# Triangular inverses and VectorE's work in a DeltaNet block: VectorE's steps dealt anew, beta as an exponent's bias, triangles joined by predicated copy, level one without transposes, ring loads apart

### What does this kernel compute?

```python
h = rmsnorm(x, norm1_w); proj = h @ w_in                 # x: 1 x 1024 x 1024, float32
q, k, v = split(silu(causal_dwconv(proj[q, k, v], w)))   # 4 taps, 4 heads of 128
q = l2norm(q) * 128 ** -0.5; k = l2norm(k)
beta = sigmoid(b); g = -exp(a_log) * softplus(a + dt_bias)
# per head, in chunks: gamma = exp(G_i - G_j) for i >= j
a_mat = where(strict, (k @ k.T) * beta * gamma, 0) + I
u, w = triangular_solve(a_mat, [v * beta, k * beta * exp(G)])
for each chunk:                                          # the chain of states
    v_new = u - w @ S
    o = (q * exp(G)) @ S + ((q @ k.T) * gamma) @ v_new
    S = S * exp(G_last) + (k * exp(G_last - G)).T @ v_new
o_a = rmsnorm(o, onorm_w) * silu(z); o_b = multiscale_pool(proj[pool])
x = x + concat(o_a, o_b) @ w_out
up = causal_dwconv(rmsnorm(x, norm2_w) @ w_up, w3) + b   # 2 * 2816 columns
x = x + (silu(gate) * val) @ w_down; return rmsnorm(x, final_norm_w)
```

### What was edited?

- The convolution taps of the next head move to earlier levels and, on VectorE, behind the chain's step of each level. The key preparation (sumsq_k, decay, decay_win, kk) is one or two level steps earlier, sumsq_q one later, and VectorE's part of kk stands after the chain step numbered 11.
- Beta was multiplied into the decays by GpSimd, from a masked table that it also made. Now the logarithm of beta, with a floor of 1e-37, is the bias of ScalarE's exponentials, which become eight of 128 columns instead of two of 512.
- VectorE joined the two triangles of the key products by an addition; now by a copy predicated on a mask.
- At level one the left operand was TensorE's transpose of the first inverse, masked. Now four VectorE operations build it straight from the array "start", and the two transposes are gone.
- VectorE's and ScalarE's first steps of the next head (first_operands, first_inverse) move from the step "uw" ahead to "x0T", and x0T has projection units behind it. The masked diagonals for the last level move from level5c to level6a.
- The five ring loads, which stood behind slabs 13 to 17, stand behind 13, 15, 17, 19 and 19.

```diff
-PREP_AT = {"level3c": "sumsq_k", "level4a": "decay", "level4c": "decay_win", "level5a": "kk", "level5c": "sumsq_q"}
+PREP_AT = {"level3a": "sumsq_k", "level3c": "decay", "level4a": "decay_win", "level4c": "kk", "level6a": "sumsq_q"}
...
 FILL = (
-    (10, 10, 10, 10, 12, 8, 10, 8, 10, 6, 4, 6),
-    (10, 10, 10, 10, 12, 8, 10, 8, 10, 6, 4, 6),
-    (10, 10, 10, 8, 10, 4, 8, 6, 8, 6, 2, 6),
-    (6, 6, 6, 6, 4, 4, 0, 0, 0, 0, 0, 0),
+    (10, 10, 10, 10, 10, 8, 10, 8, 8, 6, 4, 4, 6),
+    (10, 10, 10, 10, 10, 8, 10, 8, 8, 6, 4, 4, 6),
+    (10, 10, 10, 10, 10, 6, 8, 6, 6, 4, 2, 3, 3),
+    (6, 6, 6, 6, 4, 4, 0, 0, 0, 0, 0, 0, 0),
 )
...
-TAPS = {"level2a": "kk", "level2c": "k", "level3a": "k", "level4a": "vv", "level4c": "qq", "level5a": "vvqq"}
-SILU_K_AT, SILU_QV_AT = "level3a", "level5a"
+TAPS = {"level1a": "kk", "level1c": "k", "level2a": "k", "level3c": "v", "level4a": "vqq", "level4c": "vqq", "level5a": "v"}
+SILU_K_AT, SILU_QV_AT = "level2a", "level5a"
+COUPLING_AT = CHAIN_STEPS[11]
...
-STEPS += [("x0T", None), ("uw", None)]
+STEPS += [("x0T", len(LEVEL_STEPS)), ("uw", None)]
...
-                if n >= FIRST_FFN_BEHIND and n - FIRST_FFN_BEHIND < RING:
-                    sp.wait_ge(S["dense_done"], last_use(SPLIT_SLABS[-1]))
-                    ffn(n - FIRST_FFN_BEHIND)
+                for g, behind in enumerate(RING_BEHIND):
+                    if behind == n:
+                        sp.wait_ge(S["dense_done"], last_use(SPLIT_SLABS[-1]))
+                        ffn(g)
...
                     pool_.wait_ge(S["decay_mm"], h)
+                    pool_.wait_ge(S["y0_evac"], 2 * h)
...
-            def masked_beta(h):
-                pool_.wait_ge(S["sc_dve"], 6)
-                pool_.wait_ge(S["consts_done"], 4)
-                if h:
-                    pool_.wait_ge(S["gamb_done"], h)
-                for odd in range(2):
-                    pool_.tensor_tensor(b3(beta_m[:, halfc(odd)]), bc(even_odd(beta[:, h, :])[:, odd, :], P),
-                                        bm(m_strict[:, odd, :], TT // 2), ALU.mult).then_inc(S["beta_m_done"], 1)
...
             def decays(h):
-                pool_.wait_ge(S["gam_exp"], 2 * (h + 1))
-                pool_.wait_ge(S["beta_m_done"], 2 * (h + 1))
-                for n in range(PIECES):
-                    c = piece(n)
-                    last = pool_.tensor_tensor(gam[:, c], gam[:, c], beta_m[:, c], ALU.mult)
-                last.then_inc(S["gamb_done"], 1)
...
+            act.wait_ge(S["beta_floor"], 1)
+            act.activation(lnb[:, :, :], lnb[:, :, :], ACT.Ln).then_inc(S["lnb_done"], 1)
...
+                    act.wait_ge(S["lnb_done"], 1)
                     for half in range(2):
-                        act.activation(gam[:, halfc(half)], bank(PREP_BANKS[half]), ACT.Exp).then_inc(S["gam_exp"], 1)
+                        for b in range(TT // 2):
+                            last = act.activation(gam[:, halfc(half)][:, blk(b)], bank(PREP_BANKS[half])[:, blk(b)], ACT.Exp,
+                                                  bias=lnb[:, h, 2 * b + half:2 * b + half + 1])
+                        last.then_inc(S["gam_exp"], 1)
...
+                    elif step == "x0T" and h + 1 < HEADS:
+                        first_inverse(h + 1)
...
-                        if h + 1 < HEADS:
-                            first_inverse(h + 1)
...
+            dve.tensor_scalar(lnb[:, :, :], beta[:, :, :], 1e-37, None, ALU.max).then_inc(S["beta_floor"], 1)
...
                 elif step == "kk":
-                    dve.wait_ge(S["gamb_done"], h + 1)
+                    dve.wait_ge(S["gam_exp"], 2 * (h + 1))
...
-                    dve.tensor_tensor(lmat[:, :], lmat[:, :], gam[:, halfc(1)], ALU.add).then_inc(S["l_done"], 1)
+                    dve.wait_ge(S["consts_done"], 3)
+                    dve.copy_predicated(b3(lmat[:, :]), bm(m_above[:, :].bitcast(I16), TT // 2), b3(gam[:, halfc(1)]))\
+                       .then_inc(S["l_done"], 1)
...
             def transposed_operand(h, lv):
-                dve.wait_ge(S["xt_mm"], LEVELS * h + lv)
+                dve.wait_ge(S["xt_mm"], (LEVELS - 1) * h + lv - 1)
...
@@ -1139,6 +1134,13 @@
                     dve.tensor_tensor(c3(inv_rhs[own_half(p), :]), b3(bank(7)[own_half(p)])[:, :, own_half(p)],
                                       bm4(m_own[:, 0, :], own_half(p)), ALU.mult).then_inc(S["rhs_done"], 1)
+                for t in range(2):
+                    for q in range(2):
+                        src = start[own_half(q), :].rearrange("p (a t n) -> p a t n", t=2, n=P)[:, :, t, own_half(q)]
+                        dst = inv_lhs[own_half(t), :].rearrange("p (a q n) -> p a q n", q=2, n=CH)[:, :, q, :]
+                        mask = m_own[own_half(q), 0, :].unsqueeze(1).to_broadcast([CH, 2, CH])
+                        last = dve.tensor_tensor(dst, src, mask, ALU.mult)
+                last.then_inc(S["lhs_done"], 1)
...
                         if step.endswith("a"):
-                            transposed_operand(h, lv)
+                            if lv > 1:
+                                transposed_operand(h, lv)
+                            if lv == LEVELS:
+                                final_diagonals(h)
...
-                            if lv == LEVELS - 1:
-                                final_diagonals(h)
...
                         if step == "level6a" and h + 1 < HEADS:
                             x0(h + 1)
-                        if h + 1 < HEADS:
-                            conv_taps(dve, h + 1, TAPS.get(step, ""), taken)
+                        due = TAPS.get(step, "")
+                    elif step == "x0T" and h + 1 < HEADS:
+                        first_operands(h + 1)
                     elif step == "uw":
                         dve.wait_ge(S["fin_mm"], 2 * h + 1)
                         dve.tensor_copy(fin_lhs[:, quarter(0)], bank(4)[:, quarter(0)]).then_inc(S["fin_dve"], 1)
                         if h + 1 < HEADS:
-                            first_operands(h + 1)
                             prep(h + 1, "queries")
                         dve.wait_ge(S["m_mm"], 3 * h + 2)
...
                             dve.wait_ge(S["o_mm"], h)
                         dve.tensor_copy(parity(m_k, 0)[:, 0:2, :], b3(bank(3)[:, 0:2 * P])).then_inc(S["m_evac_dve"], 1)
-                    elif step in CHAIN_STEPS and h:
-                        chain(h - 1, step)
-                    elif step in PREP and h + 1 < HEADS:
+                    elif step in CHAIN_STEPS:
+                        if h:
+                            chain(h - 1, step)
+                        if step == COUPLING_AT and h + 1 < HEADS:
+                            prep(h + 1, "kk")
+                        if step != "chain0":
+                            if h + 1 < HEADS:
+                                conv_taps(dve, h + 1, due, taken)
+                            due = ""
+                    elif step in PREP and step != "kk" and h + 1 < HEADS:
                         prep(h + 1, step)
                 evacuate_to(PASS_END[h + 1])
...
             def transpose_inverses(h, lv):
-                if lv > 1:
-                    pe.wait_ge(S["y_upd"], (LEVELS - 1) * h + lv - 1)
-                else:
-                    pe.wait_ge(S["y0_evac"], 2 * (h + 1))
+                pe.wait_ge(S["y_upd"], (LEVELS - 1) * h + lv - 1)
...
-                        pe.wait_ge(S["lhs_done"], LEVELS * h + 1)
...
-                        transpose_inverses(h, lv)
+                        if lv > 1:
+                            transpose_inverses(h, lv)
                         pe.wait_ge(S["rhs_done"], rhs_count(h, lv))
                         level_sums(h, lv)
...
-FIRST_FFN_BEHIND = 13
+RING_BEHIND = (13, 15, 17, 19, 19)
```

More of the change, by code:

```diff
@@ L188, in block_program @@
         fin_lhs = sb("fin_lhs", [P, HALF])
-        beta_m = sb("beta_m", [P, SEQ])
+        shifts = sb("shifts", [P, (LEVELS + 1) * P])
         gam = sb("gam", [P, SEQ])
@@ L238, in block_program @@
         m_tri = sb("m_tri", [P, 2, CH], BF16)
-        m_strict = sb("m_strict", [P, 2, P], BF16)
+        m_above = sb("m_above", [P, P], BF16)
+        lnb = sb("lnb", [P, HEADS, TT])
         m_ge = sb("m_ge", [P, P], BF16)
         col_i, row_i, xor_i = (start[:, n * P:(n + 1) * P].bitcast(I32) for n in range(3))
-        shift_i = beta_m[:, 0:(LEVELS + 1) * P].bitcast(I32).rearrange("p (l n) -> p l n", n=P)
+        shift_i = shifts[:, :].bitcast(I32).rearrange("p (l n) -> p l n", n=P)
         wba = t1[:, 0:KT * 8].rearrange("p (k n) -> p k n", k=KT)
@@ L299, in block_program @@
             sumsq_mm lnk lnq rk_done rq_done kn_done qn_done right_done decay_mm decay_win_mm gam_exp gwin_exp
-            gamb_done gti_done kk_mm l_done b0_done x0_done v_T_mm vb_done k_T_mm kd_done
-            qk_mm aqk_done qg_done x0T_mm y0_evac s_mm t1_evac xt_mm rhs_done lhs_done own_set own_done tri_done fin_dve fin_mm fin_act beta_tabs beta_m_done y_mm y_upd
```

(9 more changed lines are left out.)

### Where does the old version spend its time?

How to read it: one execution, slowest core, us unless ns; L and a number is a source line. 1 busy time by engine, 2 the same in 40 slices (tenths; PEclk the granted TensorE clock), 3 DMA queues, 4 the chain that set the end, 5 groups by cost and what they waited for, 6 DMA issues and landing times.

```text
span 427.7 us, 7393 instructions; the slowest of 8 cores (419.0 to 427.7 us)
## 1 busy us (share of the span) xinstructions
PE 380.0 (89%) x2922; PEld 324.0 (76%) x2922; DVE 242.0 (57%) x509; ACT 173.5 (41%) x301; POOL 150.7 (35%) x157
## 2 busy tenths in 40 slices
PE   0799997989789997799869898989999999999994
PEld 0557865767567776677759786988999999999993
DVE  5997997676836659547664546424433333333333
ACT  3873365155430545204442242314444443334444
POOL 9323356722609028500210051002444334444340
PEclk9999999999889999899997999999888888888897
DMA  7931101007500021000399821500798777877101
GB/s 205 307 123 51 50 2 34 16 2 214 181 0 2 2 98 51 0 2 2 87 302 306 306 85 51 198 0 2 233 310 279 261 262 280 286 271 259 72 0 50
DMA packets 13170, 56.02 MB, mean 131 GB/s; under 512 B 1744, under 2 KB 3024, under 8 KB 10064
## 3 DMA queue, kind: packets, MB, share of 16 engines
q1 hardware_dynamic: 12848, 55.40, 38.8%
q10 hardware_dynamic: 288, 0.16, 0.3%
HBM read 55.03 MB, written 0.52 MB: 130 GB/s over the span
## 4 chain that ended last, share of the span: by engine, by line
PE 68%; DVE 12%; issue 7%; ACT 5%; DMA 5%; POOL 2%; SPq 0%; DVEq 0%; ACTq 0%; POOLq 0%
PE ps L1745 21%; PE ps L1445 16%; PE ps L1561 3%; DMA big<-in_xT 3%; PE ps L1723 3%; PE ps L1725 3%; PE ps L1727 2%; DVE rstd_row L963 2%; DMA stage<-in_w_in 2%; PE ps L1519 2%; PE ps L1383 2%; PE ps L1371 2%; PE ps L1531 2%; PE ps L1403 2%; DVE kv L398 2%
## 5 line engine op out<-in xcount | busy, mean ns | idle before, releaser
L1745 PEld LDWEIGHTS ps<-kv,ring 128*128 128x128 f32 x704 | 95.1, 216 | 1.7
L1745 PE MATMUL ps<-kv,ring 128*128 128x130 f32 x704 | 95.2, 301 | 0.0
L622 POOL TENSOR_TENSOR slab_lo<-ring,slab_hi 128x1024 fp32r<-128x1024 f32 x22 | 51.9, 2361 | 107.8 <-ACT slab_hi L869 107.8
L1284 DVE SCALAR_TENSOR_TENSOR raw<-ps,cols,raw 128x128 f32<-128x128 f32 x88 | 30.9, 351 | 70.8 <-ACT raw L879 69.1
L1445 PE MATMUL ps<-xw_hi,slab_hi 128*128 128x512 f32 (+1 forms) x120 | 49.4, 411 | 0.0
L1445 PE MATMUL ps<-xw_lo,slab_hi 128*128 128x512 f32 (+1 forms) x120 | 48.5, 404 | 0.0
L1445 PE MATMUL ps<-xw_hi,slab_lo 128*128 128x512 f32 (+1 forms) x120 | 48.1, 401 | 0.0
L879 ACT ACTIVATE raw<-ps,cols 128x128 f32<-128x128 f32 x44 | 20.1, 457 | 51.7 <-PE ps L1745 51.7
L513 POOL TENSOR_TENSOR slab_lo<-stage,slab_hi 128x256 fp32r<-128x256 f32 x24 | 18.3, 794 | 58.3 <-ACT slab_hi L638 58.3
L783 ACT ACTIVATE t<-ps 128x256 f32<-128x256 f32 x24 | 9.2, 383 | 60.2 <-PE ps L1371 60.2
L1445 PE MATMUL ps<-xwn,stage 128*128 128x146 f32 x176 | 26.9, 300 | 3.8 <-DMA stage<-in_w_in 3.7
(11 more groups left out here) (307 smaller groups left out, 713.2 us busy)
## 6 DMA issues: line engine op xcount, KB each, us to landing
ring<-in_w_up SPq DMA_DIRECT2D x22, 1024.0 KB, 7.4
ring<-in_w_down SPq DMA_DIRECT2D x22, 512.0 KB, 8.2
stage<-in_w_in SPq DMA_DIRECT2D x20, 512.0 KB, 5.4
big<-in_xT SPq DMA_DIRECT2D x8, 512.0 KB, 12.5
big<-in_w_out SPq DMA_DIRECT2D x1, 2560.0 KB, 14.0
big<-in_w_out SPq DMA_DIRECT2D x1, 1024.0 KB, 6.9
xwn<-in_xT SPq DMA_DIRECT2D x1, 520.0 KB, 3.7
big<-in_w_out SPq DMA_DIRECT2D x1, 512.0 KB, 5.4
```

The costliest lines, as they stand in the source:

```text
L622: pool_.tensor_tensor(down_lo[:, g % 2, :], ring_down(g), down_hi[:, g % 2, :].bitcast(F32), ALU.subtract)\
L1284: dve.scalar_tensor_tensor(y, bank(up_bank(g, e))[:, LEAD - tap:WIN - tap], cols[:, c + LEAD - tap:c + LEAD - tap + 1], y, ALU.mult, ALU.add)\
L1745: last = pe.matmul(bank(up_bank(g, e))[:, 0:WIN], ring_up(g)[:, e, k, :], h2[:, k, :], start=(k == 0), stop=(k == KT - 1))
```

### How long did it take before?

| What | Value |
|---|---|
| Median of three runs | 430.15 us |
| The profiled execution's own time | 429.42 us |
| Its span, core 2, the slowest (cores: 419.0 to 427.7) | 427.7 us |
| PE busy | 380.0 us, 89% |
| DVE busy | 242.0 us, 57% |
| ACT busy | 173.5 us, 41% |
| POOL busy | 150.7 us, 35% |
| The chain that ended last | PE 68%, DVE 12%, issue 7%, ACT 5%, DMA 5%, POOL 2% |
| Mean granted TensorE clock, core 2 | 0.924 |

### What was expected?

TensorE, busy 380.0 of 427.7 us, was taken as the bound. Terms 1.6 + 4 + 3 + 2 + 2.5 = 13.1 us, less some 40%, left about 7.5: 422.5 us, 8 chances in 10 between 416.5 and 428.5.

### Did it help?

New time over old: 0.9692, so faster.

The new kernel takes 416.19 us (median of six runs), against 430.3 us for the kernel before; the ratio is 0.9692, with a 95% interval from 0.9657 to 0.9728. The forecast was 422.5 us, with 416.5 us as the low end: the direction was right, the gain of 14.1 us nearly twice the forecast 7.7 us, and the time just under the range.

A forecast was written before the change was run, and what follows sets the result against it.

The forecast's parts named there:

- Level one, 1.6 us of transposes and 4 us of waits: Level one: four pairs of transposes taken out, about 1.6 us; most of the wait for ScalarE's first inverse gone, 4 us.
- Beta's product and the coupling matrix, 3 us: GpSimd's beta product leaves the key path: 2.0 us coupling-matrix wait vanishes, start-up about 1 us shorter; 3 us.
- The chain of states, 2 us: Chain of states: waits of 4.8 us, blamed on taps before the update, halve with taps behind the chain step; 2 us.
- The ring loads, 2.5 us: Spreading the ring loads takes most of the 3.7 us TensorE waited for one projection slab; 2.5 us.
- A loss of 40%, in part to a lower granted clock: Some 40% of 13.1 us lost: one core's rows, next engine uncovered, TensorE perhaps granted less than its mean of 0.924.

### Why the kernel is faster, and why the forecast was too small

**The main cause.** The new schedule is the largest part of the gain: VectorE's steps in a new order, with projection units behind x0T, the step near the end of a pass. Alone on the old kernel it gave 423.8 us (ratio 0.978) and took 8.0 us off the time to the output projection, mean of the eight cores, which the whole change brought from 263.1 to 247.2 us, so half of the whole 15.9 us; put back alone in the new kernel it cost 5.8 us (422.0 against 416.2). The mechanism that the traces show is the order on one engine. TensorE waited 4.8 us in three waits for the update of the state. The two of 2.8 and 1.1 us stood behind the masked diagonals, 2.97 and 1.40 us of VectorE's time just ahead of the update; the schedule put the diagonals behind it, and the wait is 0.9 us. With the schedule put back, waits of about 1.2 and 1.1 us behind the diagonals returned. The wait of 2.0 us for the coupling matrix goes as well. The Trainium skill, "Perfetto Trace Analysis", section "Tensor Engine Instruction (MATMUL, LD_WEIGHTS)", says that VectorE and ScalarE take their instructions strictly in order; by that rule the traces agree, for the update started as the diagonals ended. How the 8.0 us divide between the diagonals, the taps, the key steps and the projection units is open, since the schedule was only moved as a whole.

**The rest** is the beta bias, copy and ring loads, and the early first steps. Going from the schedule alone to the whole change without its part at level one, the transposes kept and the first steps late, took another 4.9 us off that mean; the beta product accounts for 1.6 of it and the ring loads for 1.1, when put back singly. The copy by predicate and GpSimd's new wait were not tried by themselves, so 2.2 us of it have no named cause. Early first steps with the transposes kept took off 6.9 us more, and leaving the transposes out gave 3.9 us of that back.

Point by point:

- **Level one, 1.6 us of transposes and 4 us of waits: this step failed.** The forecast said that six VectorE operations would be covered by the projection units and the uw products. They were covered for level one, which starts at once, but they stand ahead of the copy of fin_lhs, the left operand of the product that ends the current head's pass, and TensorE waits 3.7 us for that copy in three heads, 0.61, 2.21 and 0.86 us. In the longest, two of the four new operations took 1.14 and 1.04 us, beside products of GpSimd as long, instead of 0.28 us each; that is 1.6 us of the 3.7. A new wait of GpSimd, for y0_evac, had put its products there; with the first steps late they came behind the four operations, and none of the four took over 0.30 us in any pass. With the two transposes put back and nothing else, the kernel took 411.9 us, 4.3 us less than the new kernel. Behind the longest of these waits, at the end of head 1's pass, TensorE's clock fell to 1.2 GHz on six of eight cores, and without the wait on none. What removes ScalarE's wait in the passes is the early place of the first steps, not the missing transposes: with the transposes kept and the steps early, that wait of 5.8 us shrank to 1.6 us, all at start-up. With the steps late instead, the missing transposes did pay: 414.7 against 418.0 us. Level one as a whole is worth 1.8 us by the times (418.0 - 416.2, which is within the spread of the first, 413.9 to 420.9) and 3.0 us by the mean time to the output projection (250.2 - 247.2), and not 5.6. The four operations have half the columns and half the partitions of the one they replace, and each is far more than a quarter as long: the four together took 1.19 us, against 0.42 us for the masked copy of 256 columns. The Trainium skill, "VectorE: DVE Perf Modes", section "The TRN2 errata", says that VectorE's operations from SBUF pay a fixed latency for each instruction, so that many small tiles pay it many times; the trace fits it, at 0.28 to 0.29 us for 128 columns from SBUF and 0.42 us for 256, though the latter read PSUM.
- **Beta's product and the coupling matrix, 3 us: near in the sum, wrong in the owner.** The 2.0 us wait vanished also with the schedule alone and GpSimd's product still there, so it belongs to the schedule as well; with the old schedule and no product it did not return either. The product's own part is the start-up, 1.8 us when it was put back; 1 us had been forecast.
- **The chain of states, 2 us: this step failed, in the cause as in the size.** The forecast put the waits for the state down to convolution taps ahead of the chain's update, and a half of them off. No tap stood there: it was the masked diagonals, which the forecast did not price, and which the change moved out of the way. The wait went down by 3.9 us. Taps did stand ahead of another step of the chain, the operand called right, and the waits for that fell only from 2.9 to 2.5 us. That the direction came out is luck in this step. And the schedule did more than this term held: 8.0 us of mean time, of which 4.9 us are idle time in the passes.
- **The ring loads, 2.5 us: too large.** Put back alone they left the time at 416.2 us and cost 1.1 us of mean time. The waits for slabs did not go with the change: 3.7 us before on core 2 became none on that core, but cores 0, 3 and 6 still waited 3.9, 3.1 and 3.2 us, and the mean of the eight cores went from 3.6 to 2.5 us. The forecast took one core's row for all.
- **A loss of 40%, in part to a lower granted clock: this step failed.** Less waiting went with a higher clock before the output projection. The sum of (1 - granted clock) over all stretches of 1 us from 40 us up to there fell from 8.6 to 4.2 us, mean of the cores. On core 2 of the kernel before TensorE was busy 1.95 us of the 4 from 110 us on, and then ran most of the next 8 us at 1.2 GHz. So removed waits paid beyond their own rows, 8.1 us of idle time in the four passes (20.9 to 12.8) and 4.4 us of clock, where a loss had been expected. The two are not in proportion: with the schedule put back the idle time was 4.9 us higher and the loss by the clock 3.4 us, lower than the new kernel's 4.2. In the feed-forward part, where no wait was removed, the median was 1.1 us longer (127.2 against 126.1), which says nothing of the change: four cores of the kernel before took 127.2 to 127.4 us, as the new one's, and the other four, one die, 122.4 to 124.9.

The sum of 13.1 us before the deduction was thus close to the measured 14.1 us, but through an overrated level one and ring, an underrated schedule with the wrong cause, and a clock with the wrong sign. That is luck, and not a sum that held.

### What carries over to other kernels?

Before moving work of the next stage forward on an in-order engine, look at what of the current stage stands behind it on that engine: moving the first steps early cut a wait of 5.8 us to 1.6, and four small operations put into the same place made a new one of 3.7 us. Before naming what delays an awaited operation, read the row just ahead of it on its engine: the delay here was the diagonals, and not the taps that the forecast blamed. An operation taken from TensorE and given to VectorE pays only if VectorE's next instruction is not awaited; put the awaited copy first. And where short waits of TensorE precede drops of its clock, a removed wait can be worth more than its row, for the stretch behind it.

### What did the runs show of the hardware?

The drops of the granted clock before the output projection, to 1.2 GHz from 2.4, come in equal pieces: the smallest costs about 1.7 us in the measure above, and longer ones a multiple of that. The kernel before had 5.1 such pieces per core on average (8.6 / 1.7), the new one 2.5; core 7 of the new kernel had five, in two drops, and a span of 413.9 us, core 2 none and 402.7 us, in the same execution. Of these 11.2 us between two cores of one execution 8.5 are the drops, and the kernel's time is that of the unluckiest core. This is the new kernel's core 7, just before and in its two drops:

```profile
162.00:166.00 4.00, 1.79 (x15) 1.50 (x14) 3.93 (x7) 1.29 (x3) 3.52 (x4) 1.00 0.00 0
...
204.00:206.00 2.00, 0.18 (x2) 0.00 (x0) 1.97 (x5) 1.64 (x3) 0.00 (x0) 1.00 0.82 248
...
166.00:174.00 8.00, 7.99 (x50) 7.32 (x51) 3.24 (x10) 0.94 (x3) 1.81 (x3) 0.57 0.01 2
206.00:218.00 12.00, 10.50 (x83) 9.32 (x84) 5.76 (x13) 3.71 (x6) 2.10 (x1) 0.57 0.73 210
```

And this is TensorE's timeline of the same core at the two places:

```profile
165.82 1.77 PE L1410 MATMUL ps<-big,fin_lhs 128*128 128x128 f32 x8 [2.21 <-DVE fin_lhs L1234]
...
207.50 2.29 PE L1452 MATMUL ps<-xwn,stage 128*128 128x146 f32 x8 [3.32 <-DVE z_all L1003]
```

Each drop stands right behind a wait, of 2.21 and of 3.32 us. The first is the wait for fin_lhs at the end of head 1's pass, which the change brought. A drop begins there, between 166 and 170 us, on six of the eight cores, and on none with the transposes put back or with the first steps late, where that wait is gone. The wait does not bring a drop each time: with the ring loads or the beta product put back it was as long, and three of eight cores dropped. The kernel before had a drop at about that place, beginning between 168 and 172.5 us, on all eight cores, around its wait of 2.8 us for the state. The drop at 166 us has no DMA load on it (share 0.01), so DMA traffic is not needed for one. The Trainium skill, "TensorE: Matmul & The Clock Gate", section "What's actually happening", says that idleness throttles the clock and activity releases it; the trace agrees.

In the feed-forward part, cores of one execution differed in another way. With the transposes put back, six cores ran it in 110.9 us and two, cores 0 and 1, in 128.4 and 128.6 us. From 290 to 340 us, core 0 and then core 3 of the same die:

```profile
290.00:340.00 50.00, 50.00 (x325) 47.63 (x324) 17.30 (x53) 20.21 (x44) 19.35 (x9) 0.81 0.80 273
```

```profile
290.00:340.00 50.00, 50.00 (x383) 47.32 (x382) 20.15 (x62) 23.70 (x50) 23.62 (x10) 1.00 0.93 319
```

A mean clock of 0.81 lasted over the whole stretch on cores 0 and 1 while cores 2 and 3 had 1.00, with the same instructions and the same data sizes. The Trainium skill, "TensorE: Matmul & The Clock Gate", section "Seeing it yourself", says that a current limit holds a whole die at 13/16 of the full clock under dense matmuls. The value fits (0.8125); that it takes the whole die does not fit these two cores of one die, and here the measurement decides.

VectorE's elementwise operations with both inputs in SBUF took much longer beside such an operation of GpSimd. On all eight cores of the kernel before, the two diagonals took 1.52 and 1.42 us in head 1's pass, beside GpSimd's products of 1.23 and 1.48 us, and 0.67 to 0.69 us in the other passes. In the new kernel GpSimd's products came behind the diagonals, which took 0.67 to 0.69 us in every pass; the clash had moved to the small operations of level one, 1.14 and 1.04 us instead of 0.28.
